# q and k by token rows, taps spread over more stages, w_o loaded earlier in the gate stage, P·V alternating heads

### What does this kernel compute?

```python
h = rms_norm(x, norm_mix_g[l])
proj = h @ w_in[l]
a, glu_gate, q, k, v, g_a, g_b = jnp.split(proj, SPLITS, axis=-1)      # 512 x5, 1024 x2
y_conv = conformer_conv(a, glu_gate, ...)      # u = a*sigmoid(gate); 31-tap depthwise conv; layer_norm; silu; @ w_pw
q = rms_norm(q.reshape(heads), q_norm_g[l])    # per head, 64 elements
k = rms_norm(k.reshape(heads), k_norm_g[l])
y_attn = neighbourhood_attention(q, k, v.reshape(heads), rpb[l]) @ w_attn_out[l]
merged = jax.nn.sigmoid(g_a) * y_conv + jax.nn.sigmoid(g_b) * y_attn
x = x + merged @ w_o[l]
x = x + moe_ffn(rms_norm(x, norm_ffn_g[l]), ...)
```

### Which lines change?

q and k are computed like v, with token rows on the partitions: the squares are summed per head by a reduction on VectorE, the root and reciprocal have 8 columns, and four transposes per tile bring q or k to channel rows, with the norm's weight applied as ScalarE copies them out. The stages' order becomes v, k, q, each weight loaded whole. The taps are shared out anew and LN_STEP is 7; w_o is loaded after the weights of gate channel block 11 and not after block 8; P·V alternates the two heads of a pair; the first Sqrt is run on a constant at the start. The buffers move accordingly.

```diff
-        LN_STEP = 10
+        LN_STEP = 7
 def values(pe, u):
-            for hh in range(2):
-                pe.wait_ge(s["pT_ev"], 2 * u + hh + 1)
-                for i in range(n):
+            pe.wait_ge(s["pT_ev"], 2 * u + 2)
+            for i in range(n):
+                for hh in range(2):
 SyncE
-            for c in range(2, KD + 1):
+            for c in range(2, 2 * KD - 4):
                 load_gates(sp, c)
-
-            sp.wait_ge(s["m_done"], 2 * KD)
             sp.dma_start(wo_sb, w_o.rearrange("(k p) n -> p k n", p=P)).then_inc(s["wo_in"], 16)
 TensorE
-            pe.wait_ge(s["ones_ready"], 3)
-            for i in range(4 * PAIRS):
-                q_or_k(i)
+            def k_or_q(i):
+                if i == 0:
+                    pe.wait_ge(s["k_w_lo"], 5)
+                if i == NT:
+                    pe.wait_ge(s["q_w_lo"], 4)
...
+                t = i % NT
+                    for j, (xp, wp) in enumerate(((hT_hi, hi), (hT_hi, lo), (hT_lo, hi))):
+                        mm = pe.matmul(qk_bank(i), xp[:, k, P * t:P * t + P], wp, start=(k == 0 and j == 0), stop=(k == KD - 1 and j == 2))
+                mm.then_inc(s["qk_done"], 1)
+            def turn_qk(i):
+                pe.wait_ge(s["qn_ready"], i + 1)
...
+                for a in range(PAIRS):
+                    mm = pe.transpose(ps[2 + i % 2][:, P * a:P * a + P], qk_tmps(i)[1][:, P * a:P * a + P], ident)
+                mm.then_inc(s["qk_T"], 1)
+            pe.wait_ge(s["v_w_lo"], 4)
+            for t in range(NT):
+                value_rows(t)
+            for i in range(2 * NT):
+                k_or_q(i)
                 if i >= 1:
-                    square_sums(i - 1)
...
+                    turn_qk(i - 1)
+            pe.wait_ge(s["qk_ev"], NT + 2)
             score(pe, 0)
+            turn_qk(2 * NT - 1)
+            pe.wait_ge(s["qk_ev"], 2 * NT)
             score(pe, 1)
 ScalarE
+            act.wait_ge(s["warm_ready"], 1)
+            act.activation(st[:, 151:152], st[:, 150:151], ACT.Sqrt).then_inc(s["warm_ready"], 1)
...
-                if it in (5, 6):
-                    qk_split_hi(act, it - 5)
+                if it in (4, 5, 6):
+                    v_split_hi(act, it - 4)
+
+            v_split_hi(act, 3)
 VectorE
+                if it == 2 * NC - 1:
+                    v_split_lo(dve, 3)
                 if it >= 3:
-                    taps(dve, (5, 5, 6, 6, 5)[it - 3])
+                    taps(dve, (5, 5, 5, 6, 4)[it - 3])
...
+            for t in range(NT):
+                if 1 <= t <= 5:
+                    k_split_lo(dve, t - 1)
+                taps(dve, 3 + (t % 2 == 0))
+            for i in range(2 * NT):
...
+                dve.tensor_reduce(ss, sq.rearrange("p (h d) -> p h d", h=HEADS), AX, ALU.add).then_inc(s["ss_ready"], 1)
+                taps(dve, 1)
                 dve.wait_ge(s["qrms_ready"], i + 1)
-                dve.reciprocal(inv_t[i % 2], rms_t[i % 2]).then_inc(s["qrstd_ready"], 1)
+                dve.reciprocal(rs, rms).then_inc(s["qrstd_ready"], 1)
...
+                dve.tensor_tensor(rows.rearrange("p (h d) -> p h d", h=HEADS), qk_bank(i).rearrange("p (h d) -> p h d", h=HEADS),
+                                  rs.unsqueeze(2).to_broadcast([P, HEADS, HD]), ALU.mult).then_inc(s["qn_ready"], 1)
+                if 2 <= i <= 5:
+                    q_split_lo(dve, i - 2)
+                elif i < 2 * NT - 2:
+                    taps(dve, 1 + i % 2)
-                taps(dve, 1)
-            for t in range(NT):
-                taps(dve, 4)
```

More of the change, by code:

```diff
@@ L93, in parts @@
             return nc.alloc_sbuf_tensor_at(name, [P, cols], F32R, offset=main_at + 4 * at)[:, :]
[L95 to L98, removed]
+        kT = whole("kT", 0, 4096).rearrange("p (a t) -> p a t", a=PAIRS)
+        qT = whole("qT", 4096, 4096).rearrange("p (a t) -> p a t", a=PAIRS)
+        at_hi = parts("at_hi", 4096, 4096).rearrange("p (a t) -> p a t", a=PAIRS)
+        at_lo = parts("at_lo", 0, 4096).rearrange("p (a t) -> p a t", a=PAIRS)
         x_first = whole("x_first", 8192, 8192).rearrange("p (t d) -> p t d", t=NT)
@@ L118, in build @@
         ag_hi = [parts(f"ag_hi{i}", 4096 * i + 2048, 2048) for i in range(2)]
-        qk_raw = [whole(f"qk_raw{i}", 8192 + 2048 * i, 1024) for i in range(2)]
-        qk_lo = [parts(f"qk_lo{i}", 8192 + 2048 * i, 1024) for i in range(2)]
-        qk_hi = [parts(f"qk_hi{i}", 8192 + 2048 * i + 1024, 1024) for i in range(2)]
         wv_raw = whole("wv_raw", 12288, 4096)
@@ L124, in build @@
         wv_hi = parts("wv_hi", 32768, 4096)
+        wk_raw = whole("wk_raw", 4096, 4096)
+        wk_lo = parts("wk_lo", 4096, 4096)
+        wk_hi0 = parts("wk_hi0", 46976, 2048)
+        wk_hi1 = parts("wk_hi1", 36864, 1536)
+        gate_at = -(-nc.sbuf_base // 32) * 32
+        gate_row = sb("gate_row", D)
+        wk_hi2 = nc.alloc_sbuf_tensor_at("wk_hi2", [P, 512], F32R, offset=gate_at)[:, :]
+        wq_raw = whole("wq_raw", 12288, 4096)
+        wq_lo = parts("wq_lo", 12288, 4096)
+        wq_hi = parts("wq_hi", 32768, 4096)
         g_raw = [whole(f"g_raw{i}", o, 1024) for i, o in enumerate((32768, 34816))]
@@ L130, in build @@
         o_hi = [parts(f"o_hi{i}", o, 512) for i, o in enumerate((37376, 47488))]
-        head_ones = whole("head_ones", 36864, P)
         sig_ag = [whole(f"sig_ag{i}", 36992 + 512 * i, 512) for i in range(2)]
-        sq_t = [hr_t[:, 512 * i:512 * (i + 1)] for i in range(2)]
-        rms_t = [hr_t[:, 1024 + 512 * i:1024 + 512 * (i + 1)] for i in range(2)]
-        inv_t = [slot_mem[:, 512 * i:512 * (i + 1)] for i in range(2)]
+        qk_tmp = [whole(f"qk_tmp{i}", 36864 + 512 * i, 512) for i in range(3)]
+        k_tmp = [slot_mem[:, 512 * i:512 * (i + 1)] for i in range(3)] + [gate_row[:, 512:1024]]
+        q_tmp = qk_tmp + [gate_row[:, 0:512]]
         mid_sb = [slot_mem[:, 2 * MID * i:2 * MID * (i + 1)].rearrange("p (h k) -> p h k", h=2) for i in range(2)]
@@ L180, in build @@
         rows_in = hr + [wring[:, D * i:D * (i + 1)] for i in range(2)]
-        gate_row = sb("gate_row", D)
         cst = sb("cst", C_END)
@@ L194, in build @@
         ps = [ctx.enter_context(nc.psum_tensor(f"ps{i}", [P, 512], F32)) for i in range(8)]
-        s = {n: sem(n) for n in """const_in small_in row_in bias_in0 bias_in1 x_in0 x_in1 x0_in x1_in x2_in x3_in x4_in x5_in x6_in x7_in ag_in0 ag_in1 qkw_in0 qkw_in1 vw_in gw_in0 gw_in1 wo_in misc_in
+        s = {n: sem(n) for n in """const_in small_in row_in bias_in0 bias_in1 x_in0 x_in1 x0_in x1_in x2_in x3_in x4_in x5_in x6_in x7_in ag_in0 ag_in1 kw_in qw_in vw_in gw_in0 gw_in1 wo_in misc_in
             ssq_ready rms_ready rstd_ready h_ready h_T hT_hi_ready hT_lo_ready
-            ag_w_hi ag_w_lo qk_w_hi qk_w_lo v_w_hi v_w_lo g_w_hi g_w_lo at_hi_ready cv_hi_ready cv_lo_ready
+            ag_w_hi ag_w_lo k_w_hi k_w_lo q_w_hi q_w_lo v_w_hi v_w_lo g_w_hi g_w_lo at_hi_ready cv_hi_ready cv_lo_ready
             ag_done sig_ready u_ready padded conv_step
-            ones_ready qk_done sq_ready ss_done qg_ready qrms_ready qrstd_ready qn_ready v_done v_ev
+            warm_ready qk_done sq_ready ss_ready qg_ready qrms_ready qrstd_ready qn_ready qk_T qk_ev v_done v_ev
             s_done s_biased p_ready rowinv_ready pn_ready pT_done pT_ev o_done o_ev
@@ L260, in load_ag @@
                              ).then_inc(s[f"ag_in{c % 2}"], 16)
[L262 to L265, removed]
         def load_gate(sp, c):
@@ L319, in qk_bank, with qk_tmps, wk_hi @@
             return ps[(0, 1, 6, 7)[i % 4]][:, :]
+        def qk_tmps(i):
+            tmp = (k_tmp, q_tmp)[i // NT]
+            return tmp[i % 2], tmp[2 + i % 2]
+        def wk_hi(k):
+            if k < 4:
+                return wk_hi0[:, 512 * k:512 * k + 512]
+            return wk_hi1[:, 512 * (k - 4):512 * (k - 3)] if k < 7 else wk_hi2
         def keys_of(j):
@@ L462, in ag_split_lo, with k_split_hi, k_split_lo, q_split_hi @@
                                   ag_hi[c % 2][:, 1024 * g:1024 * (g + 1)], ALU.subtract).then_inc(s["ag_w_lo"], 1)
[L464 to L470, removed]
+        K_PIECES = [(wk_hi0[:, 0:1024], 0), (wk_hi0[:, 1024:2048], 1024), (wk_hi1[:, 0:1024], 2048), (wk_hi1[:, 1024:1536], 3072), (wk_hi2, 3584)]
+        K_ENDS = (1024, 2048, 3072, 3584, 4096)
+        def k_split_hi(act, j):
+            act.wait_ge(s["kw_in"], 16)
+            act.activation(K_PIECES[j][0], wk_raw[:, K_PIECES[j][1]:K_ENDS[j]], ACT.Copy).then_inc(s["k_w_hi"], 1)
+        def k_split_lo(dve, j):
+            at, end = K_PIECES[j][1], K_ENDS[j]
+            dve.wait_ge(s["k_w_hi"], j + 1)
+            dve.tensor_tensor(wk_lo[:, at:end], wk_raw[:, at:end], K_PIECES[j][0], ALU.subtract).then_inc(s["k_w_lo"], 1)
+        def q_split_hi(act, j):
+            act.wait_ge(s["qw_in"], 16)
+            act.activation(wq_hi[:, 1024 * j:1024 * (j + 1)], wq_raw[:, 1024 * j:1024 * (j + 1)], ACT.Copy).then_inc(s["q_w_hi"], 1)
+        def q_split_lo(dve, j):
```

(130 more changed lines are left out.)

### Where does the old version spend its time?

How to read it: one execution, slowest core, us unless ns; L and a number is a source line. 1 busy time by engine, 2 the same in 40 slices (tenths; PEclk the granted TensorE clock), 3 DMA queues, 4 the chain that set the end, 5 groups by cost and what they waited for, 6 DMA issues and landing times.

```text
span 1921.2 us, 31618 instructions
## 1 busy us (share of the span) xinstructions
PE 1820.5 (95%) x8283; PEld 1266.2 (66%) x8284; DVE 1197.3 (62%) x1889; ACT 712.3 (37%) x1223; POOL 339.5 (18%) x348
## 2 busy tenths in 40 slices
PE   6999977898999999998999999999999999999998
PEld 5787754586778845543666666666666666666665
DVE  4479997677432224644657778566676676688664
ACT  5113226611511112201435455434344444365442
POOL 0000000000000010110223333232333332333232
PEclk9999989999999999999999999999999999999999
DMA  5201101011131131412677889867686787789972
GB/s 183 78 11 44 49 28 39 7 33 50 33 135 46 33 148 66 184 47 97 233 222 251 289 301 353 274 194 255 204 299 220 257 277 262 255 294 357 319 240 32
DMA packets 105382, 321.84 MB, mean 168 GB/s; under 512 B 15472, under 2 KB 56560, under 8 KB 80368
## 3 DMA queue, kind: packets, MB, share of 16 engines
q1 hardware_dynamic: 75056, 241.89, 33.3%
q0 software_dynamic: 27968, 70.84, 15.6%
q10 hardware_dynamic: 2304, 8.39, 1.1%
HBM read 295.88 MB, written 56.62 MB: 183 GB/s over the span
## 4 chain that ended last, share of the span: by engine, by line
PE 88%; DVE 5%; ACT 4%; issue 2%; DMA 1%; SPq 0%; ACTq 0%; DVEq 0%
PE ps L388 27%; PE ps L405 17%; PE ps L933 13%; PE ps L962 6%; PE ps L851 5%; PE ps L878 5%; PE ps L375 5%; DVE conv_u L557 3%; PE ps L951 3%; ACT probs L498 2%; PE ps L1025 1%; PE ps L395 1%; PE ps L365 1%; ACT probsT L506 1%; DMA o_raw<-w_conv_out 1%
## 5 line engine op out<-in xcount | busy, mean ns | idle before, releaser
L405 PE MATMUL ps<-main,rest 128*128 x736 | 335.8, 599 | 14.6 <-issue 14.3
L388 PE MATMUL ps<-w_hi,x_hi 128*128 (+1 forms) x752 | 304.2, 405 | 7.1 <-issue 6.8
L433 DVE TENSOR_TENSOR w_lo<-main,w_hi (+1 forms) x256 | 296.0, 1217 | 4.8 <-ACT w_hi L427 4.8
L388 PE MATMUL ps<-w_hi,x_lo 128*128 (+1 forms) x752 | 295.7, 393 | 0.0
L388 PE MATMUL ps<-w_lo,x_hi 128*128 (+1 forms) x752 | 294.7, 392 | 0.0
L427 ACT ACTIVATE w_hi<-main (+1 forms) x256 | 256.6, 1059 | 12.9 <-SPq L293 12.3
L405 PEld LDWEIGHTS ps<-main,rest 128*128 128x128 f32 x736 | 132.4, 190 | 157.3 <-issue 156.9
L817 POOL DMA_INDIRECT out<-rest x92 | 157.5, 1712 | 383.8 <-DVE rest L1457 272.4
L665 DVE SCALAR_TENSOR_TENSOR rest<-rest,ps 128x256 f32<-128x256 f32 x93 | 61.9, 666 | 178.0 <-ACT rest L537 178.0
L655 DVE TENSOR_TENSOR x_lo<-ps,x_hi 128x512 fp32r<-128x512 f32 x188 | 121.0, 685 | 78.4 <-ACT x_hi L513 78.4
L311 POOL DMA_INDIRECT rest<-h_rows,rest x96 | 101.6, 1058 | 377.6 <-issue 257.9
(11 more groups left out here) (213 smaller groups left out, 2675.1 us busy)
## 6 DMA issues: line engine op xcount, KB each, us to landing
main<-w_gate SPq DMA_DIRECT2D x64, 1024.0 KB, 5.2
main<-w_up SPq DMA_DIRECT2D x64, 1024.0 KB, 7.8
main<-w_down SPq DMA_DIRECT2D x64, 1024.0 KB, 10.0
g_raw<-w_in SPq DMA_DIRECT2D x16, 512.0 KB, 3.8
x_first<-x SPq DMA_DIRECT2D x8, 512.0 KB, 7.8
ag_raw<-w_in SPq DMA_DIRECT2D x8, 512.0 KB, 7.2
qk_raw<-w_in SPq DMA_DIRECT2D x8, 512.0 KB, 3.6
wo_sb<-w_o SPq DMA_DIRECT2D x1, 4096.0 KB, 13.5
```

Source lines behind the costliest of these rows:

```text
L388: mm = pe.matmul(ps[2 + par][:, :], xp[:, cols], gu_cols(wp, e, k), start=(k == 0 and i == 0), stop=(k == KD - 1 and i == 2))
L405: mm = pe.matmul(ps[4 + n][:, :], hsT2[par][:, P * k:P * k + P], dn_cols(e, k, n), start=(k == 0), stop=(k == KF - 1))
L433: dve.tensor_tensor(w_lo[:, bass.ds((e % 2) * GU + j * PIECE, PIECE)], raw_gu[:, bass.ds((e % NGU) * GU + j * PIECE, PIECE)], w_hi[:, bass ...
```

### How long did it take before?

| | us |
|---|---|
| median of 3 runs | 1920.94 (1914.4 to 1922.49) |
| profiled execution | 1923.03 (span 1921.2) |
| busy in the span: PE, DVE, ACT | 1820.5, 1197.3, 712.3 |
| 24 matmuls of one q, k or v step, in the chain of waits | about 5.5 |
| the split of a 128x1024 and a 128x512 weight (L488, L490) | 1.22, 0.68 |
| ACT in the chain at 4.12 and at 6.58 us, lines 438 and 440 | 1.28 each |
| PE busy in 250 to 300, 300 to 350, 350 to 400 us | 38.1, 39.6, 43.8 of 50 each |
| granted clock there, as a share | 0.90, 0.93, 0.97 |

### Faster or slower?

About level: a run takes 0.37% less time than it did.

The kernel after the change takes 1914.72 us (median of 20 runs, 1910.82 to 1918.10), the kernel before 1921.41 us (median of 20). The ratio is 0.9963, 95% interval 0.9954 to 0.9972: 7 us faster, half of the forecast.

The account below looks back on a forecast made before the run. The prediction took TensorE to set the pace where the change acts, with VectorE making it late. Its terms, -7 - 6.5 - 2.5 - 3.7 + 3 + 6 - 3 = -14 us, gave 1907 us, range 1896 to 1917.

Parts of the forecast that it names:

- Direction: Whole kernel: faster by over 0.5% at chance 0.66, within 0.5% at 0.30, slower at 0.04.
- matmul stages: q and k on TensorE: sixteen column-sum steps of 0.86 us become four transposes of 0.44 us each step, 6.5 us less.
- the layer norm's wait: Gate stage: layer norm three steps sooner, seven taps left behind step 6; TensorE's wait grows from 6.7 to about 12.5 us.
- entering attention: Door of attention: TensorE's 8.2 us wait goes, less 1 to 2 us for the last q tile's chain, 7 us net.
- P·V: Attention's value product: alternating the two heads gives perhaps 3 us.
- the warmed table: Start of the kernel: warming the Sqrt table takes 2.5 us of table loads off.
- The wait of 3 us for the last quarter of v's weights: Before the values: that quarter is split only after the last sigmoid, so TensorE waits about 3 us, a loss.
- the w_o load: Gate stage: loading w_o earlier removes TensorE's wait of 3.7 us.
- the last q tile's round trip: Entry to attention: square, sum, root, scaling and transposition of that tile, allowed 1 to 2 us.

### Why was the prediction half right?

The kernel became 7 us faster, and the forecast was 14 (1907 us). Direction, matmul stages and the layer norm's wait were right. Three gains forecast with 12.5 us together (entering attention, P·V, the warmed table) came to under 2 in the profiled pair, and one was put too small.

**Main cause of the outcome.** q and k by token rows with the taps moved ahead are worth 15 to 16 us (1904.35 us with only that part of the change, 1920.61 for the kernel before beside it), and the earlier w_o load about another 5 (the gate stage took 276.72 us with it and 281.59 without). The layer norm three steps sooner gives 14 to 15 of those some 20 us back: with LN_STEP set back to 10 and all else kept, the kernel took 1899.50 us in place of 1914.72, and the gate stage 276.72 us in place of 291.07. At step 7 seven taps and a weight split are still queued on VectorE, TensorE waits 12.6 us for them, and the sixteen matmuls behind the wait take 8.80 us in place of 6.87, since the granted clock behind the wait is 0.50 to 0.60 of full (half is 1.2 GHz).

**Right: the layer norm's wait.** It was forecast to grow from 6.7 to about 12.5 us, by three more taps of 1.3 us and the split of 1.9, and it measured 12.6. The slow clock behind it (1.9 us) was not in the forecast, but the shorter wait before had one too (2.2 us). The forecast did not ask whether the layer norm had to move: at step 10 the wait is zero.

**Right: the matmul stages.** Four transposes were to take 0.44 us in place of 0.86, sixteen times, 6.5 us; they take 0.44, and the 24 tiles of q, k and v together became 7.6 us shorter. The last q tile's transposes lie behind this stretch, in the entry to attention. The wait of 3 us for the last quarter of v's weights measured 2.9.

**Too small: the w_o load.** It was put at its wait of 3.7 us. With the load put back alone the kernel took 1921.15 us, 6.4 more, and its wait was 3.3 us; with the load, the P·V order and the warmed Sqrt all put back at LN_STEP 10 it took 4.9 more than with LN_STEP 10 alone, with a wait of 3.0. In the kernel before and in that last one the wait was followed by 4 us at 0.51 to 0.64 of the clock, so it can carry 2 us beyond its length. These 2 us are most of what the gate stage came out better than forecast.

**The step that failed: entering attention, forecast at 7 us net.** The forecast took the whole 8.2 us wait in front of the second scores as gain, less 1 to 2 us for the last q tile's round trip through ScalarE and VectorE. The wait did go. But from the end of the last projection matmul to the first gate matmul the kernel took 116.4 us before and 115.6 after, 0.8 less, entry and attention together. Two more kernels that run the same program up to there (LN_STEP back at 10; the w_o load put back) took 115.3 and 113.8 us, so the gain is 0.8 to 2.6 us. The forecast read the wait as all loss, and it was partly cover: while VectorE worked off its taps, the last v tile had been copied out, the first scores stood ready and the Exp table was loaded. ScalarE's timeline, the kernel before first:

```profile
265.69 0.60 ACT L1105 ACTIVATE v_rows<-ps 128x512 f32<-128x512 f32 x1 [4.84 <-PE ps L864]
266.31 1.28 ACT L498 ACT_TABLE_LOAD   x1
275.66 0.51 ACT L498 ACTIVATE probs<-probs,st 128x256 f32<-128x256 f32 x1 [8.07 <-DVE st L577]
```

```profile
264.47 1.28 ACT L521 ACT_TABLE_LOAD   x1
265.76 0.51 ACT L521 ACTIVATE probs<-probs,st 128x256 f32<-128x256 f32 x1
```

The chain of the kernel after shows what came into the place of the wait:

```profile
259.66 0.60 ACT qk_tmp L1122
...
260.29 0.69 DVE st L1324
260.98 0.40 DVE conv_u L580
...
262.32 0.70 DVE gate_row L1331
...
263.07 0.67 PE ps L909 x4
...
263.76 0.70 ACT qT L1136
...
264.50 1.70 PE ps L343 x4
```

Square, row sum, root under a tap, scaling, transposes and copy of the last q tile take 4.9 us before the second unit's scores can start, where 1 to 2 us were allowed: this is the term that was mis-sized. ScalarE, busy with the same tile, loads the Exp table only at 264.47 us, 1.28 us; before, that load ran at 266.31 us, 9 us ahead of the first exponential. VectorE first works on attention at 262.93 us, 3.3 us after the last projection matmul, against 9.5 before. The lead then melts: the first exponential comes 6.1 us after that matmul, against 10.0 before, and the third unit's output is copied 22.1 us after it (281.70 us), against 23.6 before (289.24). That the round trip is on the path was shown by lengthening it: with three more taps in it (3.9 us) the kernel took 3.4 us longer than with LN_STEP 10 alone, and the stretch into the gate stage 2.8. How the remainder divides between the table load, the slow clock and the filling of the units was not separated. The slow clock is not new (0.50 to 0.51 of full from 271 to 280 us before, 0.50 to 0.63 from 272 to 279 after), but before, TensorE stood idle for the first half of it.

**The step that failed beside it: P·V, forecast at 3 us.** The matmuls became shorter on TensorE (33.5 to 29.4 us busy), and its wait for ScalarE's copies longer (17.4 to 22.7). With the heads taken one after the other again the kernel took 1914.18 us against 1914.72, and the stretch from the last projection matmul to the gate stage 115.5 us against 115.6. So TensorE's matmul time in P·V does not set the pace of attention; in the chain of waits ScalarE and VectorE stand between the matmuls.

**The step that failed at the start: the warmed table, forecast at 2.5 us.** Two table loads of 1.28 us left ScalarE's path, and the forecast took their whole length as gain. But the first normalised row then waits for the broadcast of the norm's weight:

```profile
5.38 1.06 ACT L448 ACTIVATE rest<-x_first 128x1024 f32<-128x1024 f32 x1 [3.16 <-DMA cst<-consts]
...
6.56 0.30 ACT L450 ACTIVATE st<-st,cst 128x1 f32<-128x1 f32 x1
```

This is ScalarE's timeline of the kernel after. The root is ready at 6.86 us, and VectorE starts the row at 7.63, when the 512 KB of the weight have landed at 7.51; in other profiled kernels they landed at 7.9 to 9.1. The first a/gate matmul came at 23.60 us before, and at 22.8 to 24.4 with the warmed table: no gain that can be told from noise. The Trainium skill, "ScalarE: Activation LUTs", section "What ACT_TABLE_LOAD costs", gives about 1283 ns for a load, and the trace agrees (1.28 us); it adds about 1380 ns of drain, and the trace shows none: the exponential starts at 265.76 us, 0.01 us behind the load that started at 264.47.

In sum: the start gave 0.8 in place of 2.5, the entry and attention 0.8 in place of 10, and the gate stage and the matmuls came out 4 us better than forecast (-0.2 for +2.3, -7.6 for -6.5, and -0.6 in the a/gate stage, within what executions differ there; the 2.9 us wait as forecast). That makes 7 in place of 14.

### What carries over to other kernels?

When work moves ahead of a stage that must have all of it, count what is left when the stage comes, and do not move the stage too: three steps earlier cost 14 to 15 us here, and at the old place the wait was zero. A wait removed is worth its length only if nothing else used the time; look for what ran under it (table loads, copies, the first scores) and for the new round trip that ends last. An instruction off the start's critical path only helps down to the next input, here a broadcast load that landed 0.5 to 2.4 us after the row was otherwise ready.

### What did the runs show of the hardware?

- A wait of 12.6 us on TensorE was followed by 4 to 6 us at half clock. It cost 1.9 us beyond its length in the kernel after, and 3.3 with P·V head after head and with the w_o load put back (sixteen matmuls of 512 columns took 6.87 us undisturbed, and 8.80, 10.13 and 10.15 behind the same wait).
- Behind waits of 3 us or so the clock did not always fall. Behind the wait for an output weight in the gate stage (3.0 to 3.7 us) it fell in two profiled executions (0.51 to 0.64) and stayed at 1.00 in one. Behind the 2.9 us in front of v it fell in two of six (0.56 to 0.59), where the q, k and v matmuls took 138.9 and 139.3 us in place of 137.7.
- VectorE's reciprocal of 128x512 took 3.35 us and that of 128x8 0.20, so the layout of a norm decides whether its sixteen reciprocals cost 54 us of VectorE or 3. The row layout adds a sum of 0.69 us per tile.
- The same 512 KB broadcast load at the same place of the program took 5.86 to 7.43 us in six profiled kernels; the start of the kernel scatters by 1.6 us with it.
